# Causal triangle of the diagonal score blocks: a 0/1 multiplication on VectorE instead of an identity matmul on TensorE

**Trace summary.** The page is one execution under the profiler, slowest core; times in us unless marked ns, Lnnn a source line. Parts: engine busy times, 40 slices in busy tenths (PEclk is TensorE's granted clock), DMA queues, the critical chain, the costliest instruction groups (busy, mean ns, idle before and its releaser), DMA issues.

```text
span 2404.5 us, 45573 instructions; the slowest of 8 cores (2380.0 to 2404.5 us)
## 1 busy us (share of the span) xinstructions
PE 2139.4 (89%) x14006; PEld 1050.6 (44%) x14006; DVE 1375.8 (57%) x2346; ACT 1402.3 (58%) x2318; POOL 605.6 (25%) x717
## 2 busy tenths in 40 slices
PE   4668878998799988999899998999999999998888
PEld 2434324443354434444454444544445444553333
DVE  3455674468736686367834588255772456712484
ACT  4345435465446656467674687746878468883451
POOL 2221472115501162013600045010450002400031
PEclk9889989999999999999999999999999999999999
DMA  8866988747685344634445444463434633334234
GB/s 169 166 172 165 174 179 172 199 118 200 143 220 166 119 141 130 190 96 155 131 136 179 121 140 117 136 191 113 133 112 129 186 110 107 104 108 143 80 129 132
DMA packets 133656, 349.31 MB, mean 145 GB/s; under 512 B 15440, under 2 KB 22352, under 8 KB 133008
## 3 DMA queue, kind: packets, MB, share of 16 engines
q1 hardware_dynamic: 120032, 305.07, 41.6%
q0 software_dynamic: 13392, 41.33, 11.2%
HBM read 337.20 MB, written 48.76 MB: 161 GB/s over the span
## 4 chain that ended last, share of the span: by engine, by line
PE 50%; DVE 14%; issue 12%; POOL 10%; DMA 7%; ACT 6%; SPq 1%; DVEq 0%; POOLq 0%; ACTq 0%
PE dd L731 16%; PE dd L1111 11%; PE dd L1046 6%; POOL SCR L712 5%; PE dd L874 4%; DMA kept_d<-WR 4%; DVE SCR L1621 4%; PE dd L1067 3%; DVE SCR L1624 3%; PE dd L926 3%; DVE HT L1443 2%; ACT PT L1344 1%; POOL SCR L709 1%; POOL SCR L656 1%; POOL XS L676 1%
## 5 line engine op out<-in xcount | busy, mean ns | idle before, releaser
L731 PE MATMUL dd<-HT,WR 128*128 128x512 bf16 (+1 forms) x3648 | 859.3, 384 | 90.6 <-DVE SCR L1624 77.4
L731 PEld LDWEIGHTS dd<-HT,WR 128*128 128x128 bf16 x3648 | 342.9, 99 | 515.9 <-issue 170.1
L1344 ACT ACTIVATE PT<-dd 128x1024 bf16<-128x1024 f32 (+2 forms) x387 | 365.7, 959 | 140.5 <-PE dd L1046 83.4
L1111 PE MATMUL dd<-SCR,WR 128*128 128x512 bf16 x1408 | 341.8, 382 | 6.0 <-DVE SCR L1624 4.0
L1358 ACT ACTIVATE SCR<-dd,VEC 128x512 f32<-128x512 f32 x352 | 272.0, 774 | 66.9 <-PE dd L731 63.0
L1621 DVE SCALAR_TENSOR_TENSOR SCR<-dd,VEC,SCR 128x511 f32<-128x511 f32 x352 | 261.6, 743 | 81.6 <-ACT ZZ L1359 79.9
L1046 PE MATMUL dd<-QTA,KR 80*128 80x512 bf16 x896 | 270.1, 383 | 18.7 <-ACT SCR L1344 7.4
L1624 DVE SCALAR_TENSOR_TENSOR SCR<-dd,VEC,SCR 128x510 f32<-128x510 f32 x352 | 263.5, 749 | 38.2 <-DVE SCR L1621 1.8
L1180 ACT ACTIVATE SCR<-XT 128x512 bf16<-128x512 f32 x128 | 80.6, 630 | 284.6 <-DVE XT L1450 274.4
L607 POOL TENSOR_TENSOR SCR<-SCR 128x512 f32<-128x512 f32 x64 | 83.6, 1306 | 645.8 <-DVE SCR L1464 645.7
L1329 ACT ACTIVATE SCR<-SCR 128x512 f32<-128x512 f32 x176 | 111.4, 633 | 212.5 <-POOL SCR L709 211.5
(11 more groups left out here) (139 smaller groups left out, 2555.8 us busy)
## 6 DMA issues: line engine op xcount, KB each, us to landing
WR<-kept_d SPq DMA_DIRECT2D x241, 512.0 KB, 4.2
WR<-kept_d SPq DMA_DIRECT2D x104, 352.0 KB, 3.4
XS<-xT SPq DMA_DIRECT2D x112, 256.0 KB, 4.4
WR<-kept_d SPq DMA_DIRECT2D x84, 256.0 KB, 3.4
kept_d<-WR SPq DMA_DIRECT2D x36, 512.0 KB, 7.6
WR<-w_up POOLq DMA_DIRECT2D x33, 512.0 KB, 8.8
XT<-xT SPq DMA_DIRECT2D x64, 256.0 KB, 4.8
yT<-OST SPq DMA_DIRECT2D x64, 256.0 KB, 4.5
```

The lines of the kernel that those rows point to most:

```text
L731: mm = pe.matmul(PSB[bank][:, 0:cols], wt[:, k, cc * 128:(cc + 1) * 128], src[:, k, 0:cols], start=(k == 0), stop=(k == KC - 1))
L1111: mm = pe.matmul(PSB[bank], wt[:, k % 11, :], ACTT[:, k, :], start=(k == 0), stop=(k == NC - 1))
L1344: act.activation(PT3[m % 3][:, 0:end], DD[m % 2][:, 0:end], AF.Exp, scale=0.125).then_inc(a_pt, 1)
```

**Starting point.**

| what | number |
|---|---|
| time, median of 3 (lowest to highest) | 2404.36 us (2399.55 to 2407.43) |
| profiled execution, slowest core, span | 2404.5 us (other cores from 2380.0) |
| PE, DVE, ACT, POOL busy | 89%, 57%, 58%, 25% |
| 90 to 130 us (attention of tile 0 among it): PE, DVE, ACT busy | 22.11, 15.27, 12.68 of 40 us |
| 260 to 380 us | 91.15, 90.50, 51.50 of 120 us |
| 850 to 1000 us | 135.69, 90.38, 86.00 of 150 us |
| 2000 to 2200 us (attention of tile 7 among it) | 192.43, 93.53, 148.43 of 200 us |
| chain that ended last | PE 50%, DVE 14%, issue 12%, POOL 10%, DMA 7%, ACT 6% |

**Reference program.**

```python
s_own = jnp.einsum('hqd,hjd->hqj', q_c, k_own, preferred_element_type=jnp.float32) * scale
k_pos = qblk * MOBA_BLOCK + jnp.arange(MOBA_BLOCK)
s_own = jnp.where((k_pos[None, :] <= q_pos[:, None])[None], s_own, -jnp.inf)
scores = jnp.concatenate([s_sel.reshape(H, Q_CHUNK, n_sel), s_own], axis=-1)
p = jax.nn.softmax(scores, axis=-1).astype(v_sel.dtype)
```

**Patch.** The exponentials of a diagonal unit are taken of the unmasked scores. A new step "triangle" of the common order multiplies, in place, the first 128 columns of each of the unit's two blocks by a constant of ones and zeros; it stands behind the scores of the next unit. The values matmuls of such a unit wait for it instead of for the exponential. The two matmuls per unit that added the constant (0 and -30000) through the identity are gone.

```diff
--- before.py
+++ after.py
@@ -58,6 +58,8 @@
 
 
 PIECES = {"u": (0, 4, 8), "gate": (0, 4, 8), "val": (0, 4, 8), "sqs": (0, 1), "down": (0, 4, 8, 11, 15, 19, 22)}
+
+TRIANGLES = 16
 
 PLACES = {"wide": ((0, 0), (512, 128)), "narrow": ((0, 256), (256, 384))}
 
@@ -116,6 +118,8 @@
             ends.clear()
             values(m - 3)
         order.append(("scores", m))
+        if m and units[m - 1][0] != "pair":
+            order.append(("triangle", m - 1))
         if m >= 2 and m - 2 not in begins:
             values(m - 2)
 
@@ -362,8 +368,8 @@
     v_init, v_mh, v_mk, v_mv, v_ht1, v_t1, v_t2, v_fin, v_km, v_g, v_bb, v_pl, v_end, v_mult = (
         sem(n) for n in ("v_init", "v_mh", "v_mk", "v_mv", "v_ht1", "v_t1", "v_t2", "v_fin", "v_km", "v_g", "v_bb",
                          "v_pl", "v_end", "v_mult"))
-    v_xadd, v_ht, v_xqd, v_xod, v_empty, v_act, v_own, v_pwt = (
-        sem(n) for n in ("v_xadd", "v_ht", "v_xqd", "v_xod", "v_empty", "v_act", "v_own", "v_pwt"))
+    v_xadd, v_ht, v_xqd, v_xod, v_empty, v_act, v_own, v_pwt, v_tri = (
+        sem(n) for n in ("v_xadd", "v_ht", "v_xqd", "v_xod", "v_empty", "v_act", "v_own", "v_pwt", "v_tri"))
 
     g_add, g_sum, g_halo, g_carry, g_mul, g_sq, g_own = (
         sem(n) for n in ("g_add", "g_sum", "g_halo", "g_carry", "g_mul", "g_sq", "g_own"))
@@ -1048,13 +1054,15 @@
                         mm.then_inc(pe_s, 1)
                     else:
                         for e, (at, q0) in enumerate(PLACES[kind]):
-                            pe.matmul(sd[:, at:at + T - q0], KR[0:80, h % 2, (kt + e) * 128:(kt + e + 1) * 128],
-                                      QTA[0:80, h, q0:T], start=True, stop=False)
-                            mm = pe.matmul(sd[:, at:at + 128], IDENT, TRI, start=False, stop=True)
+                            mm = pe.matmul(sd[:, at:at + T - q0], KR[0:80, h % 2, (kt + e) * 128:(kt + e + 1) * 128],
+                                           QTA[0:80, h, q0:T], start=True, stop=True)
                         mm.then_inc(pe_s, 1)
                 elif what == "values":
                     kind, h, kt = units[m]
-                    pe.wait_ge(a_pt, u0 + m + 1)
+                    if kind == "pair":
+                        pe.wait_ge(a_pt, u0 + m + 1)
+                    else:
+                        pe.wait_ge(v_tri, TRIANGLES * a + 2 * h + (1 if kind == "wide" else 2))
                     if kt == 0 and h:
                         pe.wait_ge(v_end, 8 * a + h)
                     if kt == 0 and h == 0 and main:
@@ -1667,6 +1675,11 @@
                     pooled(m)
                 elif what == "ht1":
                     first_norm(a + 1, m)
+                elif what == "triangle":
+                    dve.wait_ge(a_pt, u0 + m + 1)
+                    apart = PLACES[units[m][0]][1][0]
+                    block = PT3[m % 3][:, 0:2 * apart].rearrange("p (e q) -> p e q", e=2)[:, :, 0:128]
+                    dve.tensor_tensor(block, block, TRI.unsqueeze(1).to_broadcast([P, 2, 128]), op=ALU.mult).then_inc(v_tri, 1)
                 elif what == "end":
                     dve.wait_ge(pe_o, u0 + (m + 1) * (2 * a + 2))
                     if 8 * a + m >= 2:
@@ -1713,7 +1726,7 @@
         cst[64 * b:64 * b + 64, C_BONES + 64 * b:C_BONES + 64 * b + 64] = 1.0
     kk = np.arange(P)[:, None]
     qq = np.arange(P)[None, :]
-    cst[:, C_TRI:C_TRI + 128] = np.where(kk <= qq, 0.0, NEG)
+    cst[:, C_TRI:C_TRI + 128] = np.where(kk <= qq, 1.0, 0.0)
     rot = np.zeros((P, P), np.float32)
     for d in range(P):
         if (d % 64) < 32:
```

**Estimate beforehand.** In the attention stretches TensorE was taken as the bound, nearly full in the last, with earlier gaps waiting for VectorE's second convolution tap. 2404.4 - 11 (removal) + 8 (multiplications) = 2401 us, range 2386 to 2420.

**Outcome.** New time over old: 1.0115, so slower.

The changed kernel is slower: 2435.99 us median against 2405.67 us of the kernel before, a ratio of 1.0115 (95% interval 1.0091 to 1.0138), 28 us more. Ratio and interval leave out the runs in which the cores of a die ran at a lower clock, two of the five of the changed kernel and one of the five before, so that they give 28 us where the medians of all runs are 30 us apart.

What follows compares the result with a forecast made beforehand.

Steps and rivals of the forecast that it cites:

- the way to slower: Values units find VectorE behind a pair of taps, 0.25 us on each of 128 units above the credit, 2425 us.
- slower was given 26%: Whole kernel: chance 0.26 of being slower by over 0.3%, beside 0.34 for faster and 0.40 for within 0.3%.
- 11 us of credit for the removal: TensorE, attention stretches: 256 matmuls removed at 0.055 us each, 14 us, of which 11 us were credited.
- the other half of the units waits little, another 1 us: Diagonal units outside the 64 early ones: multiplications on VectorE cost 1 us in all.
- a unit of scores would cover the hand-over: Diagonal units' values wait for exponential, semaphore and multiplication, with a unit of scores between as cover; no separate size.
- 8 us in all: Added multiplications on the path: 7 us for the early units plus 1 us for the other half.
- mean busy share of 57%: VectorE is 57% busy, so most of the 45 us of added multiplications fills gaps.
- busy 192 of 200 us in the last stretch: TensorE in the last attention stretch with FFN pieces: nearly full, so all removed matmul time counts there.
- 0.35 us assumed: VectorE: duration taken for each of 128 multiplications of 128x256 bf16, 45 us of work.
- judged to fill gaps in the main: VectorE: most of the 45 us of added multiplications fills its gaps.
- 7 us for 64 early multiplications that delay the taps: First three or four stretches with FFN, TensorE already waiting for taps: one in three multiplications costs 0.35 us.

**Why the prediction was wrong.**

Forecast was 2401 us, no change that matters, in a range of 2386 to 2420 us; measured was 2436 us, 1.15% slower. The case it named as the way to slower, values that find VectorE behind a pair of taps, 2425 us, has the right mechanism; slower was given 26%. Its sizes were others: 0.25 us on each of 128 units, where 37 to 39 units were held, for 1.4 us on average, and 11 us of credit for the removal, where about 1 us was measured.

**The main cause.** The values matmuls of the 128 diagonal units, which had waited for ScalarE alone, wait for VectorE in the changed kernel. VectorE takes its steps in order and reaches the multiplication late (in the two longest holds 8 us after the exponential is done), because convolution taps, and a step that waits for GpSimd, stand ahead of it. TensorE stands still meanwhile: 37 to 39 holds per core, 52 us of gaps, 48 of them behind such work. Not all of the 52 us is lost, as other waits of TensorE get shorter. With the multiplications kept but nobody waiting for them the kernel was at 1.0042 of the kernel before in place of 1.0115, 18 us less; where multiplications of constants, which wait for no exponential, got the wait, it cost 26 us (1.0134 against 1.0024). With the multiplications one place earlier in the order, and nothing else changed, the whole computation was at 1.0038.

**The step that failed: "the other half of the units waits little, another 1 us".** The prediction said that a unit of scores would cover the hand-over, and put the price of VectorE's order at 8 us in all, most of it in the early stretches, by its mean busy share of 57%. The stretches of tiles 4 to 7 hold TensorE for 41 of the 52 us. A mean busy share does not say where an in-order engine is in its list: in a hold of 4.85 us VectorE was behind partly because it was idle, 2.01 us for GpSimd. The profile before had a sign of it: VectorE waited 69.2 us for GpSimd's L712 before the product of gate and value (L1662), in the same list that now holds the multiplications (total us, times, longest):

```profile
DVE SCR L1662 <- POOL SCR L712: 69.2, 94, 4.6
```

**The credit for the removal of the identity matmuls: 11 us were put down, about 1 us was measured** (with them taken out and nothing added, 0.9995 of the kernel before, 0.997 to 1.002). The duration was right: the next matmul started 0.05 to 0.06 us after the removed one, and the columns fell by 13.9 us. The step that failed here is that a nearly full TensorE turns this into time. It was read as busy 192 of 200 us in the last stretch, but matmul records overlap. By columns the last stretch has 181 us of work in 197, that of tile 4 150 in 172. With the removal alone the stretch of tile 4 took 172.5 us as before and that of tile 7 196.5 in place of 197.4 us: over all stretches 8 of the 14 us came back as gaps and 4 as time at the lower clock. What these gaps wait for was not taken apart.

**The length of the multiplication was close**: 0.35 us assumed, 0.29 us measured; and it does not matter, for at 8 columns in place of 128 (0.17 us) the kernel was at 1.012. In the Trainium skill, "VectorE: DVE Perf Modes", the section on the perf-mode tier table lets tensor_tensor on bf16 in SBUF do two elements per cycle, and the section on the TRN2 errata gives (N+151)/0.96 ns for an fp32 tensor_tensor of N elements. With the 128 and 8 cycles of 256 and 16 bf16 elements for N that is an estimate of 291 and 166 ns. The traces agree, with 292 and 167 ns.

**VectorE's load**, judged to fill gaps in the main, costs about 6 us over the kernel before (1.0024) and about 7 us over the removal alone (0.9995), when the multiplications are made of constants and nobody waits for them. With VectorE waiting for the exponential the kernel was at 1.0042, perhaps 4 us more (another chip, overlapping intervals). The prediction put down 7 us for 64 early multiplications that delay the taps. The size was right by luck, as the place was wrong: of the 6 us by which the attention stretches with these multiplications are longer than those with the removal alone, practically all (6.2 us) lie in tiles 4 to 7. These are single executions on two chips, so the split is a reading and not shown.

**The clock adds to a hold.** In the windows of 1476 to 1492 us around the hold of 4.85 us (busy us and count of TensorE, its weight loads, VectorE, ScalarE and GpSimd, then granted clock, DMA share, GB/s), the clock falls as TensorE stands still, to the lower of its levels (1.2 of 2.4 GHz), and stays there after the hold:

```profile
1476.00:1480.00 4.00, 2.54 (x20) 1.01 (x17) 2.24 (x4) 1.04 (x4) 3.71 (x5) 1.00 0.56 195
1480.00:1484.00 4.00, 0.09 (x3) 0.12 (x4) 3.41 (x5) 1.74 (x4) 1.79 (x4) 0.83 0.35 133
1484.00:1488.00 4.00, 4.00 (x19) 1.78 (x19) 1.03 (x3) 1.69 (x2) 3.59 (x4) 0.50 0.02 4
1488.00:1492.00 4.00, 4.00 (x17) 1.63 (x15) 3.45 (x5) 1.97 (x6) 1.41 (x2) 0.81 0.70 179
```

The seven values matmuls after it take 0.55 us in place of 0.37, the two of scores 1.04 in place of 0.60. Behind the longest hold, 5.23 us, the granted clock was 0.57 from 1520 to 1524 us and 1.00 in the 4 us after. Over all stretches the lower level cost 12 us more than in the kernel before; the prediction had no term for it. Only a part of the 12 us is the hold's: 4.0 us are there with the removal alone, and 8.6 us with multiplications that nobody waits for. The Trainium skill, "TensorE: Matmul & The Clock Gate", says under "What's actually happening" that "activity releases the throttle"; the trace agrees: 0.50 in the 4 us behind the hold, all of them work, and 0.81 over the next 4.

What stays open: the hold was worth 18 to 19 us with VectorE waiting for exponentials and 26 us without. The two were measured on different chips, and the difference was not taken apart. In the profiled executions the hold added 3.5 us of time at the lower clock in the first case and 10.2 us in the second, and 16.0 and 19.7 us of gaps.

**What to carry to other kernels.**

Before a step moves to a less busy engine, ask whose wait it now joins: a consumer that waited for one engine gets tied to the whole list of the new one, and to whatever that list waits for. Read what stands between the input's completion and the new step in that list; the mean busy share does not tell it. And matmul time taken out of a stretch is a gain only if TensorE's columns, not its busy records, fill the stretch.

**What the runs showed of the hardware that was not expected.**

A hold of 4.85 us on TensorE was followed by 4 us at half the granted clock, which comes on top of the wait itself. And the holds' 52 us cost the kernel 18 to 26 us only, as in the kernel before TensorE stood still for other engines in part of that time (1.57 us for ScalarE at the place of the 4.85 us). One VectorE operation of the FFN (the product of gate and value, 128x512, L1662 before and L1670 after) took 1.44 and 1.59 us near that hold, with GpSimd at work beside it, against a mean of 0.94 us over its 176 calls; that GpSimd is the cause was not tested.
